# Four overflow blocks of a mixture of experts, moved from between the expert groups to the end of the expert loop

### Which function is being tuned?

```python
def hier_moe(h, w_rg, b_rg, w_re, b_re, w_gate, w_up, w_down):
    t = h.reshape(-1, D_MODEL)                       # 1088 x 1024
    ...                                              # one of 4 groups, then the top 2 of its 8 experts
    comb = jnp.einsum('tk,tke->te', gate, jax.nn.one_hot(eidx, N_EXPERTS, dtype=jnp.float32))
    a = jnp.einsum('td,edf->tef', t, w_gate)         # w_gate, w_up: 32 x 1024 x 256
    b = jnp.einsum('td,edf->tef', t, w_up)
    act = jax.nn.silu(a) * b * comb[:, :, None].astype(t.dtype)
    y = jnp.einsum('tef,efd->td', act, w_down)       # w_down: 32 x 256 x 1024
```

### Which lines change?

The overflow blocks are appended to the list behind the last group, at positions 24 to 27; the groups stand at 0 to 23 without a break. The order of the weight loads follows, as do the waits of the adds. The last block is an overflow block.

```diff
@@ def block_order():
     order = []
     for q in range(NE // 4):
         order += [("e", 3 * q + r) for r in range(3)]
-        if 3 <= q < 3 + STATIC_OVER:
-            order.append(("o", q - 3))
-    return order
+    return order + [("o", k) for k in range(STATIC_OVER)]
```

### Where does the old version spend its time?

The page is one execution under the profiler, slowest core; times in us unless marked ns, Lnnn a source line. Parts: engine busy times, 40 slices in busy tenths (PEclk is TensorE's granted clock), DMA queues, the critical chain, the costliest instruction groups (busy, mean ns, idle before and its releaser), DMA issues. The chain is left out here.

```text
span 1366.3 us, 17886 instructions
## 1 busy us (share of the span) xinstructions
PE 1231.5 (90%) x6523; PEld 637.3 (47%) x6523; DVE 704.0 (52%) x2181; ACT 323.0 (24%) x928; POOL 159.8 (12%) x171
## 2 busy tenths in 40 slices
PE   7979979999999978597999999998779999999992
PEld 3444544555555545253555556665433433333330
DVE  1218799999999995122345554455535422222210
ACT  1134344534534564021111111111001011110110
POOL 0000000000000002000000000000012333333332
PEclk9988899999999989798999999999779999999996
DMA  8860000300000040553015110003479999999952
GB/s 315 303 214 21 0 23 1 154 32 0 32 31 1 24 160 31 200 207 132 24 47 230 48 41 6 32 31 124 162 269 355 381 359 392 374 382 379 366 148 37
DMA packets 52369, 207.36 MB, mean 152 GB/s; under 512 B 14161, under 2 KB 17143, under 8 KB 38436
## 3 DMA queue, kind: packets, MB, share of 16 engines
q1 hardware_dynamic: 39611, 186.27, 35.6%
q0 software_dynamic: 12096, 17.88, 5.5%
q10 hardware_dynamic: 576, 2.10, 0.4%
HBM read 187.17 MB, written 46.56 MB: 171 GB/s over the span
## 5 line engine op out<-in xcount | busy, mean ns | idle before, releaser
L816 PE MATMUL bank<-W,G 128*128 128x512 f32 (+1 forms) x768 | 314.2, 565 | 3.7 <-DVE G L1747 2.9
L1803 DVE SCALAR_TENSOR_TENSOR W<-W,dwT 128x128 f32<-128x128 f32 (+1 forms) x1048 | 271.6, 335 | 0.0
L816 PEld LDWEIGHTS bank<-W,G 128*128 128x128 f32 x768 | 145.3, 192 | 150.6 <-issue 147.2
L1319 PE MATMUL bank<-W 128*32 128x512 f32 x1264 | 199.1, 598 | 2.2 <-DVE W L2253 1.7
L2253 DVE TENSOR_TENSOR W<-bank,cvec 128x512 f32<-128x512 f32 x56 | 36.2, 686 | 158.1 <-PE bank L1306 158.0
L1085 PE MATMUL bank<-W 128*128 128x512 f32 x256 | 113.5, 602 | 3.9 <-issue 3.9
L689 POOL TENSOR_SCALAR st<-st 128x1 f32<-128x1 f32 (+3 forms) x40 | 7.9, 198 | 915.0 <-DVE st L1901 445.0
L1267 PE MATMUL bank<-W 128*128 128x512 f32 x256 | 113.3, 595 | 0.2 <-DVE W L2140 0.2
L1319 PEld LDWEIGHTS bank<-W 128*32 128x32 f32 x1264 | 59.5, 115 | 101.3 <-issue 98.9
L1326 PE MATMUL bank<-W 128*32 128x512 f32 x632 | 103.3, 607 | 0.5 <-ACT W L1695 0.5
L1085 PEld LDWEIGHTS bank<-W 128*128 128x128 f32 x256 | 48.6, 192 | 63.2 <-issue 63.0
(11 more groups left out here) (315 smaller groups left out, 1575.6 us busy)
## 6 DMA issues: line engine op xcount, KB each, us to landing
W<-in_w_exp_gate SPq DMA_DIRECT2D x29, 1024.0 KB, 12.0
W<-in_w_exp_up SPq DMA_DIRECT2D x29, 1024.0 KB, 21.6
W<-in_w_exp_down SPq DMA_DIRECT2D x29, 1024.0 KB, 24.2
W<-in_cache_mem_k SPq DMA_DIRECT2D x8, 1024.0 KB, 5.5
W<-in_cache_mem_v SPq DMA_DIRECT2D x8, 1024.0 KB, 8.4
W<-in_w_in SPq DMA_DIRECT2D x4, 1792.0 KB, 25.8
G<-in_w_exp_gate SPq DMA_DIRECT2D x7, 1024.0 KB, 8.5
G<-in_w_exp_up SPq DMA_DIRECT2D x7, 1024.0 KB, 24.1
```

The lines of the kernel that those rows point to most:

```text
L816: mm = pe.matmul(bank[0:rows, at:at + hi - lo], HT[:, c, 0:rows], w[:, c, lo:hi], start=(c == 0), stop=(c == DC - 1))
L1319: mm = pe.matmul(B[2 + par][lo:hi, :], HG[par][:, c, lo:hi], WGU[u][:, :, c, :], start=(c == 0), stop=(c == DC - 1), skip_group_check=True)
L1803: dve.scalar_tensor_tensor(y, src, w, y, ALU.mult, ALU.add).then_inc(M["conv_tap"], 1)
```

### How long did it take before?

| | before |
|---|---|
| median of 3 runs (lowest to highest) | 1371.31 us (1365.52 to 1371.9) |
| the profiled execution: time / span of the core | 1368.4 us / 1366.3 us |
| mean granted TensorE clock | 0.952 |
| TensorE matmul busy (PE) | 1231.5 us, 90% |
| weight loads into TensorE (PEld) | 637.3 us, 47% |
| VectorE / ScalarE / GpSimd busy | 704.0 / 323.0 / 159.8 us |
| DMA, whole span | 207.36 MB, mean 152 GB/s |

### Did it help?

New time over old: 1.0062, so slower.

| | before | after |
|---|---|---|
| median of 20 runs (lowest to highest) | 1370.59 us (1365.52 to 1374.84) | 1379.45 us (1373.74 to 1383.37) |
| ratio to before, 95% interval | | 1.0062 (1.0050 to 1.0073) |
| the profiled execution: time / span | 1368.4 / 1366.3 us | 1383.37 / 1381.5 us |
| mean granted TensorE clock | 0.952 | 0.944 |
| TensorE matmul busy (PE) | 1231.5 us, 90% | 1238.9 us, 90% |

The change costs 8.9 us by the medians.

A forecast was written before the change was run, and what follows sets the result against it. TensorE was taken to set the expert stage's pace, with the weight queue falling behind. 1371.3 us plus 4.5 us of waiting for weights, the chained adds hidden, gave about 1376 us, range 1368 to 1389.

The forecast's parts named there:

- The pace: Expert stage on TensorE: 11.7 us per block, overflow or expert alike, so reordering leaves the stage's matrix work as it is.
- The lag that grows: Weight queue: issue-to-landing time grows 11.8 us per 94 us with groups alone, 4.4 us per group.
- the slack of about 39 us: Up-projection loads: limit on issue-to-landing time, from the last load, landing near 1324.3 with TensorE free at 1323.1.
- Where it bites: Block 23, last expert block: its load takes 42 us, 3 us late; counted from the end, 6 us late.
- count from the end: Last expert load: at about 10.3 us a load it lands near 1283, against a need at 1277, 6 us late.
- the term for the waiting: TensorE waiting for late expert weights: 4.5 us that nothing later gives back.
- The end: Last overflow adds: chained, they would give about 1346.5, hidden behind 4.5 us of later TensorE work.
- The sum: Whole kernel: 1371.3 + 4.5, about 1376 us.
- The rival with a faster growing queue: Queue grows 7 us per group, block 23 some 11 us late, adds cost 3 more: 1385 us; no separate chance given.
- within 0.5%: Whole kernel: outcome that the time stays within 0.5%, given chance 0.54.
- slower: Whole kernel: outcome that the changed kernel is slower, given chance 0.40.

### Why was the prediction right in direction and cause, and short in size?

The cause of the loss is that TensorE waits for expert weights. With the overflow blocks last, an unbroken row of groups (three expert blocks that share a part expert) asks for four 3 MB loads per 35.1 us from a DMA queue that is already behind. In the trace of the changed kernel TensorE stands still for 8.7 us at two blocks (3.60 us at block 18 and 5.13 us at block 21, counted from 0), each time until an up-projection load lands, and then works at a lower clock for some 5 us. That nothing else of weight is the cause is shown by loading only half of each down matrix: the changed order then took 1366.8 us and the old order 1366.8 us, and no wait for weights was left in either trace.

- **The pace, right.** Expert and overflow blocks were said to take the same 11.7 us on TensorE, so that the order by itself costs nothing. Away from the two stalls the changed kernel runs at 11.7 us an expert block and 11.3 to 11.6 us an overflow block, and with the four overflow blocks moved early it took 1369.1 us, 0.9996 of the kernel before (0.9977 to 1.0015).
- **The lag that grows, right in kind, too small in size.** The time from issue to landing was said to grow by 4.4 us per group, until it passes the slack of about 39 us. For up loads of the changed kernel the medians were 12.7, 28.4 and 36.9 us (issued from 1018, 1112 and 1158 us on), which is 5.9 and then 6.3 us per group. Over the last of these stretches, 1158 to 1205, the profile shows a DMA share of 1.02 and 382 GB/s, so there was no idle time in which an earlier issue could have been served. The trace before had 24.5 us where this one has 28.4, although the two kernels load in the same rhythm up to there. In its sixth block 32 products took 5.34 us, at a clock of 0.68, against 3.64 us in the changed kernel; the up loads issued just ahead of that took 20.4 and 20.5 us to land, the next ones 16.7 and 18.9. The next load after the sixth block took 16.8 us in the trace with the overflow blocks early, where that block was slow as well, and 18.6 and 19.3 us in the two with the waits filled, where it was not. So the growth was read from an execution in which the loads had caught up a little; what made the block slow stays open.
- **The lag behind 1184 us, overlooked.** From there on the time from issue to landing of the up loads stays between 34 and 40 us, and the loads still get later, because they are issued later: single load instructions of SyncE took up to 9.00 us, against 0.33 to 0.8 us early in the stage. TensorE was done at 1215.6 with the gate and up weights that block 21's were to replace, yet their loads were issued from 1219.97 to 1229.83:

```profile
1211.60 8.33 SPq L455 DMA_DIRECT2D W<-in_w_exp_down  x1
1219.97 3.08 SPq L450 DMA_DIRECT2D W<-in_w_exp_gate  x1
...
1229.83 2.14 SPq L451 DMA_DIRECT2D G<-in_w_exp_up  x1
```

From the free slot to the landing it was 43.4 us for block 18 and 50.0 us for block 21, although from issue to landing the first took 40.3 us and the second 35.7.

- **Where it bites, wrong.** The lateness was worked out for block 23, the last expert block. It came at blocks 18 and 21, the heads of groups, which need two new experts at once, a part expert and a wide one. TensorE was also taken as free for a block when ScalarE starts the copy that ends the block two places before it (1323.1 us for the last block). The trace before shows that it goes on for another 1.4 us then:

```profile
1321.08 3.64 PE L1326 MATMUL bank<-W 128*32 128x512 f32 x32
1324.53 0.60 PE L1319 MATMUL bank<-G,W 128*32 128x512 f32 x3
```

With that put right, the prediction's own count from the end would have found the place. Block 21 needs 30 of the 36 loads. At 10.3 us a load, counted back from the last landing at 1324.3 us, the thirtieth lands near 1262.5; at 11.7 us a block, TensorE is ready for block 21 near 1254.3. That is about 8 us late in all, and 8.7 us of waiting were measured. At block 23 the same count gives only about 5.

- **The size, too small: the term for the waiting.** It was set at 4.5 us. The trace has 8.7 us of waiting, and behind it a term that the prediction did not have: after 5.13 us without work the granted clock was 0.50, and products of 0.6 us took 1.07 us. That cost about 4 us more over both stalls. With the waits filled by products of no use, the 64 products of block 18 took 7.07 us instead of 8.35, so the standing still was what lowered the clock there. The Trainium skill, page "TensorE: Matmul & The Clock Gate", section "HAM oscillation — how this bites in real kernels", describes the same chain: a wait for DMA between stretches of matmuls lets the clock drop, and the next stretch starts slow. The trace agrees, at 0.50 behind the wait and full rate about 5 us later.
- **The end, right.** Each add of the overflow blocks waits for the add ahead of it, and this was said to hide behind TensorE's work. In both kernels the last add was issued 0.8 us after VectorE's last copy was done, and with the half down loads the two orders came out alike, adds chained or not.

The sum said 1376 us, and the median was 1379.45 us, 0.62% above the kernel before (0.50% to 0.73%), where "within 0.5%" had been called a little likelier than "slower". The rival with a faster growing queue had the growth about right (7 us per group), but put the loss at block 23 and a price on the adds. The two stalls cost 13 us in the profiled run, the slowest of the changed kernel's twenty, and the medians differ by 8.9 us. How much of the 13 us a typical execution loses is not shown. In the two runs with the waits filled, the load for block 18 also landed 3.1 us after TensorE was done with block 16, so the waiting is not peculiar to one execution.

### What carries over to other kernels?

Where weights stream through a few slots, read the time from issue to landing by stretch of the stage, not as one median, and beside it the time from the free slot to the issue: here the first stopped growing near 40 us while the loads went on getting later. If they grow, the order of blocks decides when the slack runs out, and the count to make is, for each block, the loads due by then against the loads landed by then; make it for the block that needs two new buffers at once, not only for the last. Spread blocks with little traffic over the stage or put them early (1370.6 and 1369.1 us here, against 1379.5 at the end), and add the slow clock behind a stall to its price (here nearly half as much again).

### What did the hardware show beside that?

Two loads of 1 MB issued right behind each other do not seem to land that way. For block 18 the view of DMA issues has

```profile
W<-in_w_exp_gate SPq DMA_DIRECT2D x1, 1024.0 KB, 17.6
W<-in_w_exp_up SPq DMA_DIRECT2D x1, 1024.0 KB, 40.3
```

The two were issued 2.2 us apart and landed 25 us apart, where one such load took 12.7 us from issue to landing while the queue was short. Both add to one semaphore. The Trainium skill, page "DMA: Bandwidth & Descriptors", section "Why a DMA increments its semaphore by 16 and not by 1", says that the engines of a DMA finish independently, and that of two DMAs in flight on one semaphore the later one's early completions can fill the count of the earlier. If so, the gate row shows an early part of both loads, and only the second row says when the pair is complete; this fits the rows, but no run here took it apart.

In the last block of the changed kernel eight products took 5.40 us at a mean clock of 0.72, where eight of the same form took 3.70 us just before, and in the run whose two waits were filled with 4 and 6 products of no use 3.70 us in the last block too, behind the same pauses of 1.42 and 0.47 us:

```profile
1345.76 3.70 PE L1324 MATMUL bank<-G,W 128*128 128x512 f32 x8 [0.47 <-ACT W L1693]
1350.88 0.44 PE L1347 MATMUL bank<-cst,W 128*128 128x128 f32 x2 [1.42 <-DVE W L2255]
1351.79 5.40 PE L1324 MATMUL bank<-W 128*128 128x512 f32 x8 [0.47 <-ACT W L1693]
```

The clock fell there in one execution and not in the other. In the changed order with half of each down matrix it fell there too (5.37 us), though TensorE had waited for no weights. The 5.34 us in the sixth block of the trace before, told above, are the same loss of 1.7 us, and there no pause stood ahead of the products. What decides that stays open.
